# Group-wise inversion of the chunk matrices in a gated delta rule: another interleaving with the scan

### Which function is being tuned?

```python
a_mat = jnp.eye(CHUNK, dtype=f32) + bc[..., None] * jnp.einsum('nbhid,nbhjd->nbhij', kc, kc) * dec_strict
rhs = jnp.concatenate([(bc * jnp.exp(Gc))[..., None] * kc, bc[..., None] * vc], axis=-1)
sol = lax.linalg.triangular_solve(a_mat, rhs, left_side=True, lower=True, unit_diagonal=True)
w, ub = sol[..., :dk], sol[..., dk:]
...
def step(s, xs):
    w_n, ub_n, kd_n, gl_n, qd_n, aqk_n = xs
    u = ub_n - jnp.einsum('bhcd,bhde->bhce', w_n, s)
    o = jnp.einsum('bhcd,bhde->bhce', qd_n, s) + jnp.einsum('bhij,bhje->bhie', aqk_n, u)
    return gl_n * s + jnp.einsum('bhcd,bhce->bhde', kd_n, u), o
```

### What does the change do?

Four things move, and no arithmetic changes. The columns of group 0 no longer stand between VectorE's last six products of the preparation but all behind them. Of group 1's thirty columns VectorE does eight after it has set the states to zero and seven after the first key product; the last fifteen stand inside steps 0 and 1 of the scan, and the copy that ends the group at the end of step 1. The copy that ends group 2 moves from the middle of step 5 to its end. SyncE's store of group 2 and the loads back now stand together, ahead of the row loads of step 7; before, the store stood ahead of them and the loads behind.

```diff
--- before.py
+++ after.py
@@ -950,7 +950,6 @@
     P6 = A.take("f_p6", GH, 64)
     Gs, Ts, Bi, Kd, Eg, _ = (e.g_small[:, i] for i in range(6))
     groups = ((0, 4), (4, 8), (8, TA))
-    FIRST = 14
     rows_d = e.rows_d
     e.gate_dram = nc.dram_tensor("gate_scratch", (GH, P, L), F32).ap()
     blk_d, inv_d, invt_d = (nc.dram_tensor(f"gd_{n}", (3, P, 1024), F32).ap() for n in ("blk", "inv", "invt"))
@@ -1029,14 +1028,12 @@
                 sp.wait_ge(blk_st[g], 128)
                 sp.dma_start(BK[g % 2][0:n], blk_d[g, 0:n].rearrange("u (r c) -> u r c", c=32)).then_inc(blk_ld[g], 16)
 
-            def inverses_out(g):
-                n = 8 * GH * (groups[g][1] - groups[g][0])
+            def inverses(g):
+                lo, hi = groups[g]
+                n = 8 * GH * (hi - lo)
                 sp.wait_ge(passed, g + 1)
                 sp.dma_start(inv_d[g, 0:n].rearrange("u (r c) -> u r c", c=32), BK[g % 2][0:n]).then_inc(inv_st[g], 16)
                 sp.dma_start(invt_d[g, 0:n].rearrange("u (r c) -> u r c", c=32), BT[0:n]).then_inc(inv_st[g], 16)
-
-            def inverses_in(g):
-                lo, hi = groups[g]
                 sp.wait_ge(inv_st[g], 32)
                 for d in range(2):
                     straight, turn = (inv_d, invt_d) if d == 0 else (invt_d, inv_d)
@@ -1061,8 +1058,7 @@
                 for d in range(2):
                     aqk_rows(s, d)
             sp.wait_ge(zeroed, 1)
-            inverses_out(0)
-            inverses_in(0)
+            inverses(0)
             sp.wait_ge(gate_mm, 8)
             for s in range(TC):
                 for d in range(2):
@@ -1072,16 +1068,13 @@
                 for d in range(2):
                     eg_rows(s, d)
             sp.wait_ge(zeroed, 2)
-            inverses_out(1)
-            inverses_in(1)
+            inverses(1)
             for s in range(4, TA):
-                if s == 7:
-                    inverses_out(2)
                 for d in range(2):
                     eg_rows(s, d)
                     aqk_rows(s, d)
-                if s == 7:
-                    inverses_in(2)
+                if s == 6:
+                    inverses(2)
 
         @block.gpsimd
         def _(pool):
@@ -1400,32 +1393,26 @@
                                                op0=ALU.mult, op1=ALU.mult).then_inc(nb, 1)
                 if (n + 1) % 8 == 0:
                     turn(n // 8)
-                if n == FIRST:
-                    inverse_begin(0)
-                if n >= FIRST:
-                    inverse_columns(0, 2 * (n - FIRST), 2 * (n - FIRST) + 2)
-            inverse_columns(0, 2 * (2 * TA - FIRST), 18)
             turn(2)
-            inverse_columns(0, 18, 30)
+            inverse_begin(0)
+            inverse_columns(0, 0, 30)
             inverse_end(0)
             inverse_begin(1)
-            inverse_columns(1, 0, 10)
             dve.wait_ge(gate_mm, 2 * GH)
             for d in range(2):
                 nc.vector.memset(S[:, d, 0], 0.0).then_inc(state[d], 1)
+            inverse_columns(1, 0, 8)
             for d in range(2):
                 key_product(0, d)
-            inverse_columns(1, 10, 30)
-            inverse_end(1)
+            inverse_columns(1, 8, 15)
             for s in range(TA):
                 lat = s >= TC
                 for d in range(2):
                     c = chunk[d][s]
                     dve.wait_ge(r_mm[d], s + 1)
                     TT(KT[:, eg_slot(s, d)], e.gvt[:, c].rearrange("p (h n) -> p h n", h=GH), bank(d), ALU.subtract).then_inc(r_in[d], 1)
-                if s == 5:
-                    dve.wait_ge(third, 61)
-                    inverse_end(2)
+                if s < 2:
+                    inverse_columns(1, 15 + 8 * s, 19 + 8 * s)
                 for d in range(2):
                     dve.wait_ge(k_mm[d], s + 1)
                     dve.wait_ge(gs[d], s + 1)
@@ -1444,6 +1431,13 @@
                         dve.wait_ge(adec[d], s + 1 - TC + 1)
                         dve.wait_ge(kq_mm[d], s + 1 - TC + 1)
                         TT(v, v, bank(2 + d), ALU.mult).then_inc(aqk[d], 1)
+                if s < 2:
+                    inverse_columns(1, 19 + 8 * s, min(23 + 8 * s, 30))
+                if s == 1:
+                    inverse_end(1)
+                elif s == 5:
+                    dve.wait_ge(third, 61)
+                    inverse_end(2)
     A.give("f_rows", "f_bk0", "f_bk1", "f_bt", "f_tb", "f_tmp", "f_ptmp", "f_xta", "f_xtb", "f_go", "f_eg", "f_kt", "f_kd", "f_u", "f_state", "f_gs", "f_p5", "f_p6",
            "g_small", "gqT", "gkT", "gvt")
```

### Where does the old version spend its time?

How to read it: one execution, slowest core, us unless ns; L and a number is a source line. 1 busy time by engine, 2 the same in 40 slices (tenths; PEclk the granted TensorE clock), 3 DMA queues, 4 the chain that set the end, 5 groups by cost and what they waited for, 6 DMA issues and landing times. The chain is left out here.

```text
span 3738.2 us, 32986 instructions
## 1 busy us (share of the span) xinstructions
PE 3457.3 (92%) x12660; PEld 1795.8 (48%) x12660; DVE 1521.1 (41%) x2809; ACT 749.0 (20%) x1454; POOL 556.9 (15%) x437
## 2 busy tenths in 40 slices
PE   6999999987987699999978989798899999999999
PEld 3445665546844344444434654344444444444444
DVE  3526853666444200000018565998422322122510
ACT  2004542433521000000002223233311110111000
POOL 0003420025700000000000020143300222211000
PEclk8999999988998799999998999999999999999999
DMA  6400001034243688888843032112223011110400
GB/s 241 149 23 23 1 2 34 24 102 108 69 169 142 251 316 321 318 314 315 316 158 125 0 67 88 54 50 75 74 81 124 34 45 41 39 45 28 152 23 34
DMA packets 199715, 427.59 MB, mean 114 GB/s; under 512 B 71450, under 2 KB 125882, under 8 KB 186754
## 3 DMA queue, kind: packets, MB, share of 16 engines
q1 hardware_dynamic: 190146, 394.18, 30.5%
q0 software_dynamic: 8272, 29.38, 2.6%
q10 hardware_dynamic: 1152, 2.10, 0.2%
HBM read 380.56 MB, written 43.88 MB: 114 GB/s over the span
## 5 line engine op out<-in xcount | busy, mean ns | idle before, releaser
L1851 PE MATMUL psum<-arena 128*128 128x512 f32 x1536 | 668.8, 593 | 2.4 <-DVE arena L1934 1.3
L3248 PE MATMUL psum<-arena 128*128 128x512 f32 x1232 | 533.8, 596 | 4.4 <-DVE arena L3306 3.4
L1851 PEld LDWEIGHTS psum<-arena 128*128 128x128 f32 x1536 | 288.9, 190 | 359.6 <-issue 356.6
L3248 PEld LDWEIGHTS psum<-arena 128*128 128x128 f32 x1232 | 235.5, 191 | 302.1 <-issue 296.3
L3402 PE MATMUL psum<-arena 128*128 128x512 f32 x528 | 226.9, 592 | 3.6 <-PEq L3221 3.6
L750 PE MATMUL psum<-arena 128*128 128x512 f32 (+1 forms) x512 | 198.3, 540 | 1.1 <-PEq L460 1.1
L2880 PE MATMUL psum<-arena 128*128 128x512 f32 x416 | 193.3, 608 | 3.4 <-ACT arena L2942 2.9
L2663 DVE TENSOR_SCALAR_CACHE_REDUCE arena<-arena 128x1024 f32<-128x1024 f32 (+2 forms) x192 | 173.5, 942 | 1.6
L2969 POOL TENSOR_SCALAR arena<-arena 128x128 f32<-128x128 f32 (+7 forms) x64 | 109.7, 1727 | 362.5 <-DVE arena L3003 362.5
L3402 PEld LDWEIGHTS psum<-arena 128*128 128x128 f32 x528 | 99.7, 189 | 130.9 <-issue 130.7
L2139 PE MATMUL psum<-arena 128*128 128x512 f32 (+1 forms) x384 | 161.2, 580 | 0.0
(11 more groups left out here) (513 smaller groups left out, 4639.9 us busy)
## 6 DMA issues: line engine op xcount, KB each, us to landing
arena<-in_w_gate_dram SPq DMA_DIRECT2D x32, 2048.0 KB, 7.3
arena<-in_w_up_dram SPq DMA_DIRECT2D x32, 2048.0 KB, 9.2
arena<-in_w_down_dram SPq DMA_DIRECT2D x32, 2048.0 KB, 8.1
arena<-in_w_mod_dram SPq DMA_DIRECT2D x12, 2048.0 KB, 9.9
arena<-gd_rows SPq DMA_DIRECT2D x56, 256.0 KB, 4.0
arena<-in_w_in_dram SPq DMA_DIRECT2D x22, 512.0 KB, 4.3
arena<-in_w_ffn_gate_dram SPq DMA_DIRECT2D x11, 1024.0 KB, 5.5
arena<-in_w_ffn_up_dram SPq DMA_DIRECT2D x11, 1024.0 KB, 5.3
```

The costliest lines, as they stand in the source:

```text
L1851: ins = nc.tensor.matmul(ps[:, banks + j, :], lhs[:, k], W[n][:, h, k % 4, j * 512:(j + 1) * 512], start=(k == 0), stop=(k == KD - 1))
L3248: ins = nc.tensor.matmul(out(q), left[:, k], right[:, k], start=first and k == 0, stop=last and k == 3, skip_group_check=not first)
```

### What were the times without the change?

| | |
|---|---|
| median of 3 runs | 3740.05 us (3739.45 to 3740.07) |
| the profiled execution | 3740.07 us, span 3738.2 us |
| TensorE matmul busy | 3457.3 us, 92% |
| VectorE busy | 1521.1 us, 41% |
| ScalarE busy | 749.0 us, 20% |
| GpSimd busy | 556.9 us, 15% |
| stretch 800 to 895 us | TensorE busy 73.80 us, VectorE 70.19 us, granted clock 0.86 |
| stretch 895 to 1022 us | TensorE busy 118.72 us, VectorE 52.23 us, ScalarE 68.68 us, GpSimd 103.60 us, granted clock 1.00 |

### Did it help?

Slower: a run takes 0.63% more time than it did.

| | before | changed |
|---|---|---|
| median | 3740.06 us (3739.45 to 3741.64) | 3767.97 us (3766.14 to 3768.10) |
| ratio | | 1.0063, 95% interval 1.005 to 1.0078 |
| span of the profiled execution | 3738.2 us | 3765.2 us |
| TensorE, VectorE, GpSimd busy | 3457.3, 1521.1, 556.9 us | 3469.4, 1525.1, 556.1 us |
| `stage_gdn`: first gate matmul to the next stage's first projection matmul (L1608, after L1602) | 782.1 to 1050.5: 268.4 us | 785.2 to 1074.5: 289.3 us |

The changed kernel is slower, by 27.9 us in the medians. Five further executions of it on record were somewhat faster, 3758.89 to 3766.39 us. 20.9 us of the 27.0 us of span lie in the stage; the stage began 3.1 us later, and another 2.7 us were lost in the last stage. Every engine did the same work: the busy times moved by at most 0.4% (TensorE's by 12.1 us), so most of the loss is waiting.

A forecast was written before the change was run, and what follows sets the result against it. The delta-rule stage, overlapped by no other stage, passes its change to the end: step 7 comes 14 us later, or 11 with the early lead of about 3, giving 3751 us, range 3743 to 3760.

The forecast's parts named there:

- The direction: Whole kernel: 11 us slower; slower by over 0.2% given 73%, within 0.2% 23%, faster by over 0.2% 4%.
- the late queue: SyncE before step 7: row loads queue behind group 2's store, landing and sixteen loads; step 7's subtraction comes 14 us later.
- an early lead of 3 us: Scan's first step: ends about 3 us earlier with half of group 1 moved; GpSimd carries that lead to step 5.
- the early part: Groups 0 and 1: group 0's inverse ends 4 to 5 us later, yet the first step ends about 3 us earlier.
- Nothing outside the stage: Delta-rule stage, about 782 to 1022 us: no other stage's work overlaps it, so its gain or loss reaches the end.
- The other side, 3737 us: Steps 6 and 7: rows return sooner, step 6 hides most of the wait, only the 3 us lead is left.

### Why was the prediction wrong?

The main cause of the slowdown is the place of group 2's store. The copy that finishes the group was moved to the end of step 5, and SyncE's store, its landing and sixteen loads back were put ahead of the decay rows that step 7 needs. In the kernel before, the rows of step 7 were issued at 969.69 us of the span; in the changed kernel at 999.48. GpSimd idled 20.99 us for them, and step 6 to 7 took 30.4 us instead of 14.5. With only this late part put into the kernel before, the stage grew by 15.8 us and the kernel took 3756.03 us against 3740.89. The second cause is the rest of the change: with it alone the stage grew by 5.6 us and the kernel took 3745.18 us against 3740.64. Together that is 21.4 us, and the stage of the full change was 20.9 and 22.4 us longer in two executions.

Point by point, as the prediction (3751 us, 11 slower, 3743 to 3760) had it:

- **The direction, and the late queue.** The prediction said that the rows of step 7 would wait behind the store, its landing and sixteen loads, and that this would cost 14 us. Right in mechanism and nearly in size: 15.8 us. The prediction took 4.0 us for the store and 9.6 for the loads; the trace had 4.9 us and 8.9 (985.68 to 990.55 to 999.48), nearly the same sum. The rows were in use 3.9 us behind their issue, where it had 4. The part that was too small is the last one: from the rows' landing to VectorE's first subtraction of step 7 the prediction had 10 us (some 4 for GpSimd and 6.9 from the exponentials on, partly overlapped), and the trace had 12.6 (1003.39 to 1015.99). From the exponentials on it took 10.0 us (1006.00 to 1015.99); the 6.9 us were read from step 1, where the exponentials didn't wait for masks.
- **The failed step: an early lead of 3 us, carried by GpSimd to step 5.** The prediction reckoned that moving half of group 1's inverse into steps 0 and 1 would end the first step 3 us earlier. Group 0's inverse did end 4.4 us later, as it had said (4 to 5), but the first product of step 0 came only 2.4 us later, and VectorE reached step 0 6.3 us earlier. The lead was gone after one step: the distances from step 0 to 1 and from 1 to 2 were 18.7 and 19.7 us instead of 10.9 and 12.3, so that step 1 began 1.5 us late and step 2 8.9 us late. GpSimd carried no lead either: in the distance from step 3 to 4 it idled 7.93 us for rows, and at step 6 the stage stood at +5.0 us. The prediction's sum has no term for what GpSimd's own work does to the moved columns. In their new place the VectorE instructions, which have both operands in SBUF, ran as long as the GpSimd product beside them: 1.3 us instead of 0.4 beside the large ones, 0.4 to 0.7 beside the small ones. Four columns took 9.2 us, and all fifteen moved ones 23.7 instead of 11.0. With GpSimd held back until those four were done, and nothing else changed, they took 3.4 us and that step 12.4 us; the next step then lost 3.8 us more, so the stage gained only 1.8. So instead of -3 the early part is +5 to +6 us; that is 8 us of the miss. The collision is shown to be the main part of the first step's loss; its share in the second step's is argued from the lengths of the instructions, and the rest is that the columns and the copy of 1.3 us stand in the chain at all.
- The Trainium skill's page "SBUF — State Buffer", section "Who interferes with whom", says that a VectorE instruction with two SBUF inputs contends with a GpSimd instruction that reads SBUF, and that one with at most one SBUF input, outside VectorE's two-port modes, doesn't. This case's traces agree: a pair of subtractions with one operand in PSUM took 1.29 us beside an idle GpSimd (888.57 in the kernel before), and 1.29 us beside a GpSimd product of 128x512 (893.46 with GpSimd held back until 893.50), while the column instructions went from 0.38 to 1.3. The Trainium skill's page "SBUF — State Buffer", section "Summary: rules for kernel authors", says that the second of such a pair to issue is blocked until the first finishes. By that a small instruction pays for a whole large one; the column instructions at 1.3 us beside GpSimd products of 1.3 to 1.4 us agree with it.
- **The warning in the trace of the kernel before.** There the column instructions went from 0.41 to 1.35 us at 871.95, right after GpSimd had begun its products at 871.67.
- **Nothing outside the stage.** True as far as the change goes. The first trace had 6.1 us more outside it, in instructions that are the same; a second profiled execution of the same kernel had none and took 3762.22 us. So the changed kernel has medians of 3762 and 3768 us in two sets, with single executions from 3758.89 to 3768.10. It lies above the forecast by 8 us for the columns, 2 us for the late queue, and up to 6 us that are no steady cost of it. What made those executions differ stays open; the granted clock of the first was 0.96 and 0.97 in the stretches 220 to 400 and 400 to 530 us against 0.97 and 1.00 before.
- **The other side, 3737 us,** rested on step 6 hiding the late rows. With the order of the queue alone, and the copy in its old place, step 6 did hide them (rows nearly 7 us later, no loss). The copy at the end of the step alone cost 3.0 us of step 7. With both changes in the changed kernel the rows went out 13.9 us behind step 6's first subtraction, and nearly all of that lay open.

### What carries over to other kernels?

SyncE's queue was served in order here: rows that needed nothing of group 2 went out 13.8 us behind its store. So before a store with a read-back goes ahead of a load on the path, work out when its data will be ready, and how much slack the load has. Two moves that cost 0.1 and 3.9 us of the stage alone cost 15.8 together here, since the slack was there only once. And when work is moved into another engine's gaps, size it by what runs beside it in the new place: small VectorE instructions with two SBUF operands took three times as long beside large GpSimd ones, and put into the gaps of a serial chain they made the first two steps 15.2 us longer.

### What did the runs show of the hardware?

- A VectorE tensor_tensor with both operands in SBUF, 128x184 to 128x220, took 0.35 to 0.39 us alone; of 128x198 to 128x220 it took 1.26 to 1.33 us while GpSimd ran tensor_tensor of 128x512, and of 128x184 0.54 to 0.57 beside one of 64x168 that took 0.53 to 0.62. GpSimd's own took 1.27 us alone and 1.39 to 1.41 beside VectorE's: nearly the whole price was on the side with the short instructions.
- Sixteen transfers of small blocks took SyncE 8.9 us to issue (990.55 to 999.48 in the changed kernel); the loads' first issue came 4.0 us (group 1) and 4.9 us (group 2) behind the store that they read.
